# Routed experts in passes of 128 rows: four experts of 96 rows in three passes of column groups, with six weight slots

## The chip, the core and the metric

The kernel runs on one core of one Trainium2 chip. The metric is the device time of one execution in microseconds (us); the median of three runs is taken.

## What is computed

Two layers (DEPTH = 2) of a trunk on 512 tokens of width 1024, all in float32. Each layer runs four token mixers, projects and gates them, normalizes, and then adds a mixture of experts and a gated embedding. The change is in the mixture:

```python
def _moe(x2d, router_w, router_bias, w_gate, w_up, w_down, sh_gate, sh_up, sh_down):
    scores = sigmoid(x2d @ router_w)                              # 512 tokens, 64 experts
    _, top_idx = top_k(scores + router_bias, 8)
    top_w = top_s / top_s.sum(-1, keepdims=True) * 2.5
    # for each expert e, on the rows xs of its tokens:
    #   h = silu(xs @ w_gate[e]) * (xs @ w_up[e])                 # 1024 -> 256
    #   y = (h @ w_down[e]) * weight                              # 256 -> 1024
    # summed over the 8 experts of each token
    return routed + (silu(x2d @ sh_gate) * (x2d @ sh_up)) @ sh_down
ple = sigmoid(x @ ple_gate_w[i]) * (p[i] @ ple_w[i])
x = layer_norm(DN_ALPHA * x + ffn + ple, ln2_g[i], ln2_b[i])
```

## The kernel before

The program is a loop over the two layers (`prog`), and a layer is a row of phases with a barrier of all engines behind each: `build_mixers`, `build_routing`, `build_more_rounds`, `build_experts`, `build_finish`.

**Routing** writes, for each expert, the list of its tokens into a table in DRAM: 96 places (`SLOTS`) for each expert, `token_table[place, expert]`. The table is filled by 32 indirect DMAs of GpSimd (L1600), one behind the other. Meanwhile SyncE's queue loads the shared expert's weights, and then the weights of the first four routed experts into the ring of slots (L1586 to L1588); the phase ends when both are done. `build_more_rounds` handles experts with more than 96 tokens and is jumped over when there are none.

**Experts.** `build_experts` goes through the 64 experts in order, 96 rows each, whether or not the list is full. The weights of an expert (gate and up 2 MB, down 1 MB) lie in one of `EXPERT_RING = 4` slots. Each engine runs a loop over four experts at a time. For an expert e, TensorE does, in the order of `body` (from L1960): the two transposes of h (L1965) for e, then `gate_up` (L1956) for e + 1, `flip_x` (L1945, eight transposes of the gathered rows) for e + 2, then the down projection (L1976) for e. The stationary operand of the projections is the transposed activations, 128 x 96; the moving one is the weights, 512 columns at a time:

```python
ins = pe.matmul(bg[b][:, :].rearrange("p (a n) -> p a n", a=2), xgT[:, b, k, :], w_gu[:, j, :, k, :],
                start=k == 0, stop=k == 7)
```

So an expert has 8 matmuls for gate and up and 4 for down, each 512 columns wide. In the trace a float32 matmul stands as two records, a float32 transpose as one. ScalarE (L1992, L1996, L2004, L2011) and VectorE (L2023, L2027, L2040) take the results out of PSUM. GpSimd copies an expert's column of the token list (L1916) and gathers its 96 rows of x (L1920). SyncE's queue reloads the gate/up part of a slot when `gate_up` of its expert has ended (L1872), the down part when the down projection has ended (L1876), and stores the 96 x 1024 rows of y to DRAM (L1901), in this order for each expert. Near the end it also loads the first half of `ple_gate_w` (L1897).

**Finish.** `build_finish` multiplies x1 by the two halves of `ple_gate_w` (L2232, `pg` steps), p by `ple_w`, gathers the eight y rows of each token into a ring of `NB = 12` buffers (L2155), adds them up and normalizes. The second half of `ple_gate_w` is loaded at its start (L2134), and the second `pg` step waits for it (`ple_gate_in`).

In the mixers some matmuls are already placed in column groups of TensorE's array. The group of columns is the group of PSUM partitions that the output names. `y_bank` (L1429) uses four groups of 32 columns, L1443 and L1464 two groups of 64, L1466 and L1468 four tiles of 64 rows by 64 columns.

Of the kernel before, what the change touches and what calls it, by code (L numbers as in the profile page):

```python
# [19 lines left out]
F32 = mybir.dt.float32  # L20
I32 = mybir.dt.int32
# [4 lines left out]
P = 128  # L26
# [7 lines left out]
TOP_K = 8  # L34
# [11 lines left out]
EXPERT_RING = 4  # L46
# [1481 lines left out]
def build_routing(nc, ctx, T, layer, W, keep, sem):  # L1528
# [11 lines left out]
    sh_gu, sh_dn = sb("sh_gu", [P, 8, 512]), sb("sh_dn", [P, 2, 1024])  # L1540
# [29 lines left out]
    @block.sync  # L1570
    def _(eng):
        def load(dst, src, done):
            eng.dma_start(dst, src).then_inc(done, 16)

        rows = "(p k) n -> p k n"
        load(w_router[:, :, :], W["router_w"][layer].rearrange(rows, p=P), router_in)
        load(bias[:, :], W["router_bias"][layer].partition_broadcast(P), router_in)
        load(before[:, :], T["before"], tables_in)
        load(expert_code[:, :], T["expert_code"], tables_in)
        load(token_id[:, :], T["token_id"], tables_in)  # L1580
        load(sh_gu[:, :, 0:256], W["sh_w_gate"][layer].rearrange(rows, p=P), shared_gu_in)
# [7 lines left out]
        eng.wait_ge(weights_in, 16 * 3 * EXPERT_RING)  # L1589

# [205 lines left out]
def build_more_rounds(nc, T, layer, W, keep):  # L1796


    most = nc.values_load(keep["most"][0:1, 0:1], min_val=0, max_val=512)
    engines = (nc.sync, nc.scalar, nc.vector, nc.gpsimd, nc.tensor)  # L1800
    with nc.If(most > SLOTS):
        with nc.Fori(1, ROUNDS) as r:
            with nc.If(most > r * SLOTS):
                phase(nc, build_experts, T, layer, W, keep, r)
# [11 lines left out]
def expert_weights(W, layer, keep, e, j):  # L1816

    return [(keep["w_gu"][:, j, 0, :, :], W["exp_w_gate"][layer].rearrange("e (p k) n -> e p k n", p=P)[e]),
            (keep["w_gu"][:, j, 1, :, :], W["exp_w_up"][layer].rearrange("e (p k) n -> e p k n", p=P)[e]),
            (keep["w_dn"][:, j, :, :], W["exp_w_down"][layer].rearrange("e (k p) n -> e p k n", p=P)[e])]  # L1820


def build_experts(nc, ctx, T, layer, W, keep, r, sem):
# [5 lines left out]
    R = EXPERT_RING  # L1829
    first_round = isinstance(r, int)  # L1830
    prefix = "expert_" if first_round else "more_expert_"
# [15 lines left out]
    tokens_in, ple_in = sem("tokens_in"), sem("ple_gate_half_in")  # L1847
# [21 lines left out]
    def _(sp):  # L1869
# [18 lines left out]
        def body(e, i, j, left):  # L1888
            more = left == R
            if more or not first_round:  # L1890
                sp.wait_ge(gu_full, e + 1)
                load_gu(e + R if more else j, j)
                sp.wait_ge(y_full[1], e + 1)
                load_dn(e + R if more else j, j)
            if first_round and not more and j == 0:

                sp.dma_start(keep["ple_gate_half"][:, :, :],  # L1897
                             W["ple_gate_w"][layer].rearrange("(p k) n -> p k n", p=P)[:, :, 0:512]).then_inc(ple_in, 16)
# [7 lines left out]
        if first_round:  # L1906
            sp.wait_ge(ple_in, 16)
        else:
            for j in range(R):
                sp.wait_ge(gu_in[j], 32 * (n_exp // R + 1))  # L1910
                sp.wait_ge(dn_in[j], 16 * (n_exp // R + 1))
# [24 lines left out]
    def _(pe):  # L1936
# [23 lines left out]
        def body(e, i, j, left):  # L1960
# [3 lines left out]
            for k in range(2):  # L1964
                ins = pe.transpose(bh[:, k * SLOTS:(k + 1) * SLOTS], h[:, b, k * P:(k + 1) * P], ident[0:SLOTS, 0:SLOTS])  # L1965
# [78 lines left out]

def build_combination(nc, ctx, T, keep, sem):

    x = keep["x"]
    NB = 8
    rows = ctx.enter_context(nc.sbuf_tensor("combine_rows", [P, NB, 1024], F32))
# [39 lines left out]
def build_finish(nc, ctx, T, layer, W, keep, sem):  # L2089
# [8 lines left out]
    NB = 12  # L2098
# [5 lines left out]
    ple_w, ple_gate = sb("ple_w", [P, 2, 1024]), [keep["ple_gate_half"], sb("ple_gate_half", [P, 8, 512])]  # L2104
    p_nat, pT = sb("p_nat", [P, 4, 256]), sb("pT", [P, 2, 512])
    gate = sb("ple_sigmoid", [P, 4, 512])
    diag = sb("diag", [P, TOP_K, P])
    rows, w_now = sb("rows", [P, NB, 1024]), sb("w_now", [P, 4, 8])
    ln_g, ln_b = sb("ln_g", [P, 1024]), sb("ln_b", [P, 1024])
# [9 lines left out]
    ple_gate_in = sem("ple_gate_in")  # L2119
# [12 lines left out]
    def _(eng):  # L2132
# [5 lines left out]
        load(ple_gate[1][:, :, :], W["ple_gate_w"][layer].rearrange("(p k) n -> p k n", p=P)[:, :, 512:1024], ple_gate_in)  # L2138
# [8 lines left out]
    def _(pool):  # L2147
        y_rows = T["y_dram"].rearrange("e s d -> (e s) d")
        for i in range(4):
            for k in range(TOP_K):  # L2150
                n = i * TOP_K + k

                if n >= NB:
                    pool.wait_ge(added, n - NB + 1)
                pool.indirect_dma_start(rows[:, n % NB, :], None, y_rows,  # L2155
                                        bass.IndirectOffsetOnAxis(keep["pick_row"][:, i, k:k + 1], 0)).then_inc(row_in[n % NB], 16)
# [27 lines left out]
    def _(eng):  # L2184
# [7 lines left out]
        for step in plan:  # L2192
# [13 lines left out]
            elif kind == "rows":  # L2206
                i = a[0]
                for k in range(TOP_K):
# [3 lines left out]
                    dve(stt(x[:, i, :], rows[:, n % NB, :], w_now[:, i, k:k + 1], x[:, i, :], ALU.mult, ALU.add).then_inc(added, 1), added)  # L2212
# [13 lines left out]
    def _(eng):  # L2226
# [11 lines left out]
        for step in plan:  # L2238
# [9 lines left out]
            elif kind == "pg":  # L2248
                i, half = a
                if half:  # L2250
                    eng.wait_ge(ple_gate_in, 16)
# [12 lines left out]
            elif kind == "row_sums":  # L2264
                i = a[0]
                eng.wait_ge(diag_ready, TOP_K)
                for k in range(TOP_K):
                    n = i * TOP_K + k
                    eng.wait_ge(row_in[n % NB], 16 * (n // NB + 1))
                    for half in range(2):  # L2270
                        ins = mm(sums[half][:, :], diag[:, k, :], rows[:, n % NB, 512 * half:512 * half + 512],  # L2271
# [46 lines left out]
def prog(nc, W, T):  # L2318
    depth = W["w_in"].shape[0]
    T["alpha"] = (2 * depth) ** 0.25  # L2320
    with ExitStack() as ctx:
# [16 lines left out]
        with nc.Fori(0, depth) as layer:  # L2338
            phase(nc, build_mixers, T, layer, W, keep)
            with ExitStack() as shared:  # L2340
# [3 lines left out]
                keep["ple_gate_half"] = shared.enter_context(nc.sbuf_tensor("ple_gate_half", [P, 8, 512], F32))  # L2344
                with ExitStack() as ring:
                    keep["w_gu"] = ring.enter_context(nc.sbuf_tensor("expert_w_gu", [P, EXPERT_RING, 2, 8, 256], F32))
                    keep["w_dn"] = ring.enter_context(nc.sbuf_tensor("expert_w_dn", [P, EXPERT_RING, 2, 1024], F32))
                    phase(nc, build_routing, T, layer, W, keep)
                    build_more_rounds(nc, T, layer, W, keep)
                    phase(nc, build_experts, T, layer, W, keep, 0)  # L2350
# [36 lines left out]
```

## Time and profile before

| | us |
|---|---|
| median of 3 runs (3430.03 to 3439.28) | 3433.05 |
| the profiled execution | 3437.77 |
| its span, first to last instruction | 3436.3 |
| TensorE busy in the span | 3246.7 (94%) |
| VectorE, ScalarE, GpSimd busy | 886.0, 609.6, 523.3 |
| mean of DMA over the span | 197 GB/s |

The profiled execution is 4.7 us over the median. The expert stage of the first layer lies between 877 and 1606 us of the span, that of the second between about 2590 and 3320 us. TensorE's granted clock is given as a share of 2.4 GHz: 1.00 is 2.4, 0.50 is 1.2 GHz. A DMA share near 1 says that all 16 DMA engines had packets under way all the time.

### The profile page before, as it was taken

The page shows a single profiled execution, that of the slowest core. Times are in us where ns is not written, and L with a number is a line of the kernel's source. Part 1 is how long each engine was busy: PE and PEld are TensorE (multiplying, and loading weights), DVE is VectorE, ACT ScalarE, POOL GpSimd, SP SyncE. Part 2 cuts the span into 40 slices and gives each one's busy share as a digit, 9 for nine tenths or more (in the row PEclk, how much of TensorE's full clock was granted, in tenths as well). Part 3 has the DMA queues.
Part 4 walks back from the last instruction along what each step waited for, and adds up shares of the span by engine and source line. Part 5 has one row for each costly group of instructions (what it writes and reads, how often), then busy time and mean ns, then how long its engine had stood idle before and what let it go on. Part 6 is the DMA issues. An engine that isn't in the chain of part 4 may idle for free. (4 is left out here: it accounts for less than half of the span.)

```text
span 3436.3 us, 31747 instructions
## 1 busy us (share of the span) xinstructions
PE 3246.7 (94%) x10920; PEld 1580.1 (46%) x10920; DVE 886.0 (26%) x1638; ACT 609.6 (18%) x1328; POOL 523.3 (15%) x794
## 2 busy tenths in 40 slices
PE   8999998998799999998889999989988999999988
PEld 3555454465344444443345554544653444444433
DVE  2112554124111111111721125541241111111117
ACT  2122330101111111111121223301011111111111
POOL 1000264003101010011210002640031101010012
PEclk9999999999999999999999999999999999999999
DMA  7211423315699999996562114232166999999974
GB/s 141 74 49 62 83 62 56 98 37 215 227 337 347 343 351 353 345 352 241 184 116 74 49 62 83 62 63 91 37 215 239 344 343 353 342 350 352 339 255 167
DMA packets 245140, 677.83 MB, mean 197 GB/s; under 512 B 45920, under 2 KB 126464, under 8 KB 211968
## 3 DMA queue, kind: packets, MB, share of 16 engines
q1 hardware_dynamic: 216352, 583.63, 50.4%
q0 software_dynamic: 28672, 92.73, 10.2%
q8 instruction: 64, 1.05, 0.1%
q14 instruction: 52, 0.43, 0.0%
HBM read 614.46 MB, written 62.13 MB: 197 GB/s over the span
## 5 line engine op out<-in xcount | busy, mean ns | idle before, releaser
L1956 PE MATMUL expert_gu_bank<-expert_w_gu,expert_xgT 128*96 128x512 f32 x2048 | 903.1, 594 | 0.2
L1136 PE MATMUL act_bank<-xT,wring 128*128 128x512 f32 (+1 forms) x1728 | 770.0, 599 | 3.5 <-ACT work L727 1.4
L1956 PEld LDWEIGHTS expert_gu_bank<-expert_w_gu,expert_xgT 128*96 128x96 f32 x2048 | 324.4, 163 | 480.2 <-issue 480.2
L1136 PEld LDWEIGHTS act_bank<-xT,wring 128*128 128x128 f32 (+1 forms) x1728 | 322.4, 190 | 411.0 <-issue 406.4
L1976 PE MATMUL expert_y_bank<-expert_w_dn,expert_hT 128*96 128x512 f32 x1024 | 460.8, 592 | 0.8 <-ACT expert_hT L2004 0.8
L2027 DVE TENSOR_TENSOR expert_h<-expert_silu,expert_gu_bank 96x256 f32<-96x256 f32 x128 | 53.4, 418 | 864.5 <-ACT expert_silu L1996 864.5
L1976 PEld LDWEIGHTS expert_y_bank<-expert_w_dn,expert_hT 128*96 128x96 f32 x1024 | 160.6, 167 | 206.8 <-issue 205.6
L1916 POOL COPY expert_token_col<-expert_tokens 96x1 int32 (+1 forms) x128 | 23.0, 179 | 1171.8 <-PE expert_x_bank L1945 1145.8
L1996 ACT ACTIVATE expert_silu<-expert_gu_bank 96x256 f32<-96x256 f32 x128 | 48.5, 379 | 843.5 <-PE expert_gu_bank L1956 843.5
L2040 DVE COPY expert_y<-expert_y_bank 96x512 f32<-96x512 f32 x128 | 87.9, 687 | 375.1 <-PE expert_y_bank L1976 375.1
L1945 PEld LDWEIGHTS expert_x_bank<-ident,expert_xg 96*128 96x128 f32 x1024 | 134.2, 202 | 97.7 <-issue 64.0
L1945 PE MATMUL expert_x_bank<-ident,expert_xg 96*128 96x96 f32 x1024 | 132.2, 272 | 32.0 <-DMA expert_xg<-x_scratch,expert_token_col 32.0
L979 DVE SCALAR_TENSOR_TENSOR thm<-thm,dve_bank 128x512 f32<-128x512 f32 x64 | 44.1, 688 | 399.8 <-PE dve_bank L1136 398.3
L1920 POOL DMA_INDIRECT expert_xg<-x_scratch,expert_token_col x128 | 118.8, 928 | 103.3 <-POOL expert_token_col L1916 103.3
L1136 PE MATMUL act_bank<-wring,mixT 128*128 128x256 f32 x512 | 111.0, 379 | 3.2 <-issue 3.2
L2011 ACT COPY expert_y<-expert_y_bank 96x512 f32<-96x512 f32 x128 | 74.4, 581 | 221.0 <-PE expert_y_bank L1976 221.0
L517 POOL DMA_DIRECT2D work<-const_alibi_dram x2 | 1.1, 574 | 728.4 <-DVE cgT L970 728.4
L774 ACT ACTIVATE thm<-act_bank 128x512 f32<-128x512 f32 x64 | 38.1, 595 | 412.8 <-PE act_bank L1136 412.8
L1136 PEld LDWEIGHTS act_bank<-wring,mixT 128*128 128x128 f32 x512 | 97.1, 190 | 17.9 <-issue 4.8
L2155 POOL DMA_INDIRECT finish_rows<-y_scratch,pick_row x64 | 71.1, 1111 | 178.0 <-POOLq L2293 91.2
L2023 DVE COPY expert_xgT<-expert_x_bank 128x384 f32<-128x384 f32 x128 | 71.4, 558 | 37.3 <-PE expert_x_bank L1945 33.1
L2232 PE MATMUL finish_act_bank<-finish_ple_gate_half,x1T 128*128 128x512 f32 x128 | 61.7, 639 | 18.0 <-DMA finish_ple_gate_half<-in_ple_gate_w_dram 18.0
(335 smaller groups left out, 2954.5 us busy)
## 6 DMA issues: line engine op xcount, KB each, us to landing
expert_w_gu<-in_exp_w_gate_dram SPq DMA_DIRECT2D x128, 1024.0 KB, 10.3
expert_w_gu<-in_exp_w_up_dram SPq DMA_DIRECT2D x128, 1024.0 KB, 15.5
expert_w_dn<-in_exp_w_down_dram SPq DMA_DIRECT2D x128, 1024.0 KB, 9.1
wring<-in_w_in_dram SPq DMA_DIRECT2D x50, 1024.0 KB, 5.4
y_scratch<-expert_y SPq DMA_DIRECT2D x128, 384.0 KB, 8.9
wring<-in_w_branch_dram SPq DMA_DIRECT2D x12, 1024.0 KB, 5.0
wring<-in_w_out_dram SPq DMA_DIRECT2D x8, 1024.0 KB, 5.1
wring<-in_w_in_dram SPq DMA_DIRECT2D x18, 256.0 KB, 10.4
```

The lines of the kernel that those rows point to most:

```text
L1136: ins = mm(out, lhs, rhs, start=n == 0, stop=n == len(pairs) - 1)
L1920: pool.indirect_dma_start(xg[:, b, :], None, T["x1_dram"], bass.IndirectOffsetOnAxis(token_col[:, b:b + 1], 0)).then_inc(x_in[b], 16)
L1945: ins = pe.transpose(bx[n][:, k * SLOTS:(k + 1) * SLOTS], src, ident[0:SLOTS, 0:SLOTS])
L1956: ins = pe.matmul(bg[b][:, :].rearrange("p (a n) -> p a n", a=2), xgT[:, b, k, :], w_gu[:, j, :, k, :], start=k == 0, stop=k == 7)
L1976: ins = pe.matmul(by[n][:, :], hT[:, k, :], w_dn[:, j, k, 512 * n:512 * n + 512], start=k == 0, stop=k == 1)
L1996: act.activation(silu[:, j % 2, :], bg[j % 2][:, 0:256], ACT.Silu).then_inc(silu_done, 1)
L2011: act.copy(y[:, j % 2, 0:512], by[0][:, :]).then_inc(y_copied[0], 1)
L2023: dve.tensor_copy(xgT[:, j % 2, 4:8, :].rearrange("p a b -> p (a b)"), bx[1][:, :]).then_inc(x_copied[1], 1)
L2027: dve.tensor_tensor(h[:, j % 2, :], silu[:, j % 2, :], bg[j % 2][:, 256:512], ALU.mult).then_inc(h_ready, 1)
L2040: dve.tensor_copy(y[:, j % 2, 512:1024], by[1][:, :]).then_inc(y_copied[1], 1)
L2155: pool.indirect_dma_start(rows[:, n % NB, :], None, y_rows, bass.IndirectOffsetOnAxis(keep["pick_row"][:, i, k:k + 1], 0)).then_inc(row_in ...
L2232: ins = mm(out, lhs, rhs, start=n == 0, stop=n == len(pairs) - 1)
```

## The change

Four experts of 96 rows are 384 rows, which is three passes of 128. `pass_parts` says which experts a pass holds, and at which columns of the array: the first of three holds expert e in columns 0 to 63 and 64 to 95 and the first 32 rows of e + 1 in columns 96 to 127; the second holds 64 rows of e + 1 and 64 rows of e + 2; the third 32 rows of e + 2, then e + 3 in 32 and 64. Each part is a matmul of its own, with its expert's weights as the moving operand. Gathers, transposes, copies and stores of y take 128 rows. The order of TensorE's steps in a pass is that of an expert before. The program of a layer's 48 passes is written out, without loops. The ring has six slots for gate/up (the sixth holds the shared expert's weights in the routing phase, and is first loaded when the expert phase starts) and five for down; five experts are loaded in the routing phase instead of four. The token lists are loaded in six pieces, and VectorE makes the columns of indices from them. Both halves of `ple_gate_w` are loaded into slots 4 and 5 near the end of the expert phase. The finish phase uses the ring's memory and has 18 row buffers. The late rounds keep the old loop (`build_late_round`).

```diff
-EXPERT_RING = 4
+EXPERT_RING = 6
+DOWN_RING = 5
...
-        for j in range(EXPERT_RING):
+        for j in range(DOWN_RING):
             for dst, src in expert_weights(W, layer, keep, j, j):
                 load(dst, src, weights_in)
...
+def pass_parts(p):
+    first, e = p % 3, 4 * (p // 3)
+    if first == 0:
+        return [(e, 0, 64), (e, 64, 32), (e + 1, 96, 32)]
+    if first == 1:
+        return [(e + 1, 0, 64), (e + 2, 64, 64)]
+    return [(e + 2, 0, 32), (e + 3, 32, 32), (e + 3, 64, 64)]
...
+        for first, parts in enumerate((((0, 96, 0), (96, 32, 0)), ((0, 64, 32), (64, 64, 0)), ((0, 32, 64), (32, 96, 0)))):
+            for row, n, slot in parts:
+                sp.dma_start(lists[row:row + n, first, :], table[slot:slot + n]).then_inc(lists_in, 16)
...
+                if e + R < n_exp:
+                    for dst, src in expert_weights(W, layer, keep, e + R, e % R, 0)[0:2]:
+                        sp.dma_start(dst, src).then_inc(gu_in[e % R], 16)
+                elif e + R < n_exp + 2:
+                    half = e + R - n_exp
+                    sp.dma_start(keep["ple_gate"][half], ple_gate[:, :, 512 * half:512 * half + 512]).then_inc(ple_in, 16)
...
+            for k in range(8):
+                if k % 4 == 0:
+                    pe.wait_ge(x_copied[k // 4], p + 1)
+                for e, c, n in pass_parts(p):
+                    ins = pe.matmul(bg[b][c:c + n, :].rearrange("p (a n) -> p a n", a=2), xgT[:, b, k, c:c + n], w_gu[:, e % R, :, k, :],
+                                    start=k == 0, stop=k == 7)
...
+                for k in range(2):
+                    for e, c, m in pass_parts(p):
+                        ins = pe.matmul(by[n][c:c + m, :], hT[:, k, c:c + m], w_dn[:, e % D, k, 512 * n:512 * n + 512], start=k == 0, stop=k == 1)
...
-        load(ple_gate[1][:, :, :], W["ple_gate_w"][layer].rearrange("(p k) n -> p k n", p=P)[:, :, 512:1024], ple_gate_in)
...
-                if half:
-                    eng.wait_ge(ple_gate_in, 16)
```

TensorE in the expert phase, one expert before. The shape is output columns of the array by moving columns:

```order
L1965 MATMUL expert_h_bank<-ident,expert_h 128x96 x2
L1956 MATMUL expert_gu_bank<-expert_w_gu,expert_xgT 96x512 x8
L1945 MATMUL expert_x_bank<-ident,expert_xg 128x96 x8
L1976 MATMUL expert_y_bank<-expert_w_dn,expert_hT 96x512 x4
```

The same engine and place now: a body whose down projection belongs to a first pass of three and whose gate/up projection to the second; behind it the transposes of h and the beginning of the gate/up projection of the third pass (the pair of 32-column rows and the one of 64 come eight times in it):

```order
L2173 MATMUL expert_h_bank<-ident,expert_h 128x128 x2
L2162 MATMUL expert_gu_bank<-expert_w_gu,expert_xgT 64x512 x16
L2148 MATMUL expert_x_bank<-ident,expert_xg 128x128 x8
L2188 MATMUL expert_y_bank<-expert_w_dn,expert_hT 64x512
L2188 MATMUL expert_y_bank<-expert_w_dn,expert_hT 32x512 x2
L2188 MATMUL expert_y_bank<-expert_w_dn,expert_hT 64x512
L2188 MATMUL expert_y_bank<-expert_w_dn,expert_hT 32x512 x2
L2188 MATMUL expert_y_bank<-expert_w_dn,expert_hT 64x512
L2188 MATMUL expert_y_bank<-expert_w_dn,expert_hT 32x512 x2
L2188 MATMUL expert_y_bank<-expert_w_dn,expert_hT 64x512
L2188 MATMUL expert_y_bank<-expert_w_dn,expert_hT 32x512 x2
L2173 MATMUL expert_h_bank<-ident,expert_h 128x128 x2
L2162 MATMUL expert_gu_bank<-expert_w_gu,expert_xgT 32x512 x2
L2162 MATMUL expert_gu_bank<-expert_w_gu,expert_xgT 64x512
```

Twelve matmuls became 24 to 36 in a pass. In the first and third pass of three, tiles of 64 and of 32 columns alternate at every step of k; in the second all are of 64.

SyncE's queue at the end of the expert phase and the start of the finish phase, before:

```order
L1897 DMA ple_gate_half<-in_ple_gate_w_dram 128x8x512
L1901 DMA y_scratch<-expert_y 96x1024 x4
...
L2134 DMA finish_p_nat<-in_p_dram 128x4x256
...
L2134 DMA finish_ple_w<-in_ple_w_dram 128x2x1024
...
L2134 DMA finish_ple_gate_half<-in_ple_gate_w_dram 128x8x512
```

The same now (`expert_w_gu` is the memory that the halves and p share with the ring):

```order
L2111 DMA expert_w_gu<-in_ple_gate_w_dram 128x8x512
L2111 ISA
L2111 DMA expert_w_gu<-in_ple_gate_w_dram 128x8x512
L2116 DMA expert_w_dn<-in_exp_w_down_dram 128x2048
L2119 DMA y_scratch<-expert_y 128x1024 x4
...
L2338 DMA expert_w_gu<-in_p_dram 128x4x256
L2338 ISA
L2338 DMA expert_w_gu<-in_ple_w_dram 128x2x1024
```

The load of the second half moved from the finish phase to the last passes of the expert phase.

## Rows read from the trace of the kernel before

**Rows 1.** Busy time, granted clock and DMA in stretches of the expert stage

```profile
core 0: us, PE busy (x) PEld busy (x) DVE busy (x) ACT busy (x) POOL busy (x), PEclk, DMA share, GB/s
900.19:1591.52 691.33, 691.33 (x2076) 301.61 (x2075) 101.36 (x183) 107.19 (x244) 65.29 (x118) 1.00 0.99 342
```

**Rows 2.** Timeline of TensorE, one expert: start, us, instruction, count

```profile
900.19 7.03 PE L1956 MATMUL expert_gu_bank<-expert_w_gu,expert_xgT 128*96 128x512 f32 x16
907.06 1.02 PE L1945 MATMUL expert_x_bank<-ident,expert_xg 96*128 96x96 f32 x8
907.92 3.60 PE L1976 MATMUL expert_y_bank<-expert_w_dn,expert_hT 128*96 128x512 f32 x8
911.35 0.33 PE L1965 MATMUL expert_h_bank<-ident,expert_h 96*128 96x96 f32 x2
911.52 7.03 PE L1956 MATMUL expert_gu_bank<-expert_w_gu,expert_xgT 128*96 128x512 f32 x16
```

**Rows 3.** Timeline of TensorE in the mixers, column groups among full tiles

```profile
522.19 1.95 PE L1429 MATMUL y_bank<-work,uT 128*32 128x128 f32 x64
524.08 7.13 PE L1136 MATMUL act_bank<-xT,wring 128*128 128x512 f32 x16
531.14 1.15 PE L1443 MATMUL dve_bank<-odT,s5keep 128*64 128x64 f32 x32
...
588.90 0.66 PE L1464 MATMUL act_bank<-s5keep,odT 128*64 128x128 f32 x8
589.48 0.45 PE L1466 MATMUL act_bank<-work 64*64 64x128 f32 x8
```

**Rows 4.** Weight loads by the stationary operand's columns: duration ns min/median/max

```profile
L1429 PEld LDWEIGHTS y_bank<-work,uT x128: 106/110/110, 522.2 to 2236.9; 128*32 128x32 f32 x128
L1443 PEld LDWEIGHTS dve_bank<-odT,s5keep x192: 132/138/138, 531.1 to 2258.0; 128*64 128x64 f32 x192
L1956 PEld LDWEIGHTS expert_gu_bank<-expert_w_gu,expert_xgT x2048: 159/163/284, 878.8 to 3310.9; 128*96 128x96 f32 x187
L1136 PEld LDWEIGHTS act_bank<-xT,wring 128*128 128x128 f32 (+1 forms) x1728 | 322.4, 190 | 411.0 <-issue 406.4
```

**Rows 5.** Start of the expert stage, SyncE's queue, GpSimd and TensorE

```profile
826.15 1.65 SPq L1573 DMA_DIRECT2D expert_w_dn<-in_exp_w_down_dram  x1
869.34 0.35 SPq L1879 DMA_DIRECT2D expert_tokens<-token_table  x1
...
858.02 0.99 POOL L1600 DMA_INDIRECT token_table<-route_token_id,route_slot_id  x1 [0.30 <-issue]
872.10 0.18 POOL L1916 COPY expert_token_col<-expert_tokens 96x1 int32<-96x1 int32 x1 [13.09 <-DMA expert_tokens<-token_table]
...
877.22 1.54 PE L1945 MATMUL expert_x_bank<-ident,expert_xg 96*128 96x96 f32 x8 [17.38 <-DMA expert_xg<-x_scratch,expert_token_col]
```

**Rows 6.** Stretches of the routing phase, one of the finish phase, columns as in rows 1

```profile
810.00:820.00 10.00, 9.12 (x36) 4.94 (x35) 7.52 (x30) 5.03 (x4) 2.31 (x2) 1.00 1.02 423
820.00:830.00 10.00, 8.47 (x25) 4.19 (x26) 3.49 (x10) 1.45 (x4) 7.57 (x8) 1.00 1.01 404
...
840.00:850.00 10.00, 10.00 (x33) 4.93 (x32) 4.68 (x11) 0.76 (x2) 7.69 (x8) 1.00 0.94 354
850.00:860.00 10.00, 9.84 (x31) 4.66 (x29) 4.94 (x20) 0.76 (x2) 6.87 (x8) 1.00 0.03 6
...
1630.00:1640.00 10.00, 5.88 (x8) 2.54 (x9) 0.00 (x0) 0.00 (x0) 0.00 (x0) 0.53 1.03 408
```

**Rows 7.** Timeline of TensorE in the finish phase

```profile
1612.33 8.72 PE L2232 MATMUL finish_act_bank<-ple_gate_half,x1T 128*128 128x512 f32 x16 [6.10 <-PEq L2293]
...
1634.12 9.78 PE L2232 MATMUL finish_act_bank<-finish_ple_gate_half,x1T 128*128 128x512 f32 x16 [9.01 <-DMA finish_ple_gate_half<-in_ple_gate_w_dram]
1643.74 1.88 PE L2232 MATMUL finish_dve_bank<-finish_ple_w,finish_pT 128*128 128x512 f32 x4
1645.46 7.03 PE L2232 MATMUL finish_act_bank<-ple_gate_half,x1T 128*128 128x512 f32 x16
...
1696.96 13.90 PE L2271 MATMUL finish_row_sums<-finish_rows,finish_diag 128*128 128x512 f32 x32
```

**Rows 8.** A stretch with matmuls of 16 columns of the array, columns as in rows 1

```profile
1734.09:1740.20 6.11, 6.11 (x15) 1.45 (x16) 0.00 (x0) 0.00 (x0) 5.38 (x7) 1.00 1.12 275
...
L1136 PE MATMUL act_bank<-xT,wring 128*16 128x512 f32 x32 | 14.1, 592 | 2.0 <-DMA wring<-in_w_in_dram 1.4 <-ACT xT L661 0.7
```

More of the change, by code:

```diff
@@ L1803, in build_more_rounds @@
             with nc.If(most > r * SLOTS):
-                phase(nc, build_experts, T, layer, W, keep, r)
+                phase(nc, build_late_round, T, layer, W, keep, r)
                 phase(nc, build_combination, T, keep)
@@ L1889, in body @@
             more = left == R
[L1890 to L1898, printed above, removed]
+            sp.wait_ge(gu_full, e + 1)
+            load_gu(e + R if more else j, j)
+            sp.wait_ge(y_full[1], e + 1)
+            load_dn(e + R if more else j, j)
             for n in range(2):
@@ L1905, in _ @@
             sp.wait_ge(y_stored[n], 16 * (n_exp // 2 + 1))
[L1906 to L1911, printed above, removed]
+        for j in range(R):
+            sp.wait_ge(gu_in[j], 32 * (n_exp // R + 1))
+            sp.wait_ge(dn_in[j], 16 * (n_exp // R + 1))
     @block.gpsimd
@@ L2045, in build_combination @@
 def build_combination(nc, ctx, T, keep, sem):
     x = keep["x"]
-    NB = 8
-    rows = ctx.enter_context(nc.sbuf_tensor("combine_rows", [P, NB, 1024], F32))
+    NB = 4
+    rows = keep["w_gu"][:, EXPERT_RING - 1].rearrange("p a k n -> p (a k n)").rearrange("p (b n) -> p b n", b=NB)
     w_now = ctx.enter_context(nc.sbuf_tensor("combine_w", [P, 4, 8], F32))
@@ L2097, in build_finish @@
     keys_dve = [s for s in plan if s[0] == "pp"]
-    NB = 12
+    NB = 18
     def sb(name, shape, dt=F32):
         return ctx.enter_context(nc.sbuf_tensor("finish_" + name, shape, dt))
[L2104 to L2109, printed above, removed]
+    slot = [keep["w_gu"][:, n].rearrange("p a k n -> p (a k n)") for n in range(4)]
+    first, second = Region(slot[0], 4096), Region(slot[1], 4096)
+    ple_w, ln_g, ln_b, ple_gate = first.take(2, 1024), first.take(1024), first.take(1024), keep["ple_gate"]
+    p_nat, pT, gate = second.take(4, 256), second.take(2, 512), second.take(4, 512)
+    diag, w_now = sb("diag", [P, TOP_K, P]), sb("w_now", [P, 4, 8])
+    rows = [keep["w_dn"][:, n // 2, n % 2, :] for n in range(2 * DOWN_RING)] + [slot[2 + n // 4][:, 1024 * (n % 4):1024 * (n % 4) + 1024] for n in range(8)]
     stats, mv, rstd = sb("stats", [P, 12]), sb("mv", [P, 2]), sb("rstd", [P, 1])
@@ L2270, in _ @@
                     for half in range(2):
-                        ins = mm(sums[half][:, :], diag[:, k, :], rows[:, n % NB, 512 * half:512 * half + 512],
+                        ins = mm(sums[half][:, :], diag[:, k, :], rows[n % NB][:, 512 * half:512 * half + 512],
                                  start=k == 0, stop=k == TOP_K - 1)
@@ L2343, in prog @@
                 keep["x1T"] = shared.enter_context(nc.sbuf_tensor("x1T", [P, 8, 512], F32))
[L2344 to L2350, printed above, removed]
+                keep["w_gu"] = shared.enter_context(nc.sbuf_tensor("expert_w_gu", [P, EXPERT_RING, 2, 8, 256], F32))
+                keep["w_dn"] = shared.enter_context(nc.sbuf_tensor("expert_w_dn", [P, DOWN_RING, 2, 1024], F32))
+                keep["ple_gate"] = [keep["w_gu"][:, 4 + half].rearrange("p a k n -> p (a k n)").rearrange("p (k n) -> p k n", k=8) for half in range(2)]
+                phase(nc, build_routing, T, layer, W, keep)
+                build_more_rounds(nc, T, layer, W, keep)
+                phase(nc, build_experts, T, layer, W, keep)
                 phase(nc, build_finish, T, layer, W, keep)
```

180 lines of the change are left out of this document (167 added, 13 removed).

## The prediction

> **What bounds the kernel now.** I read the page's shares first, then the stretches, then TensorE's timeline in one period of the expert loop. In the whole stretch of steady experts TensorE has no idle time at all, at a granted clock of 1.00, while the DMA share is 0.99 at 342 GB/s [rows 1]. The two full numbers do not mean the same. 2076 records are 61 periods of 34 (16 for gate and up, 8 for down, 10 transposes) and 2 more, so a period is 691.33 / 61 = 11.33 us. The timeline explains it by TensorE alone: 16 records take 907.06 - 900.19 = 6.87 us, 0.429 us each, 24 of them 10.30 us, and the ten transposes 1.03 us [rows 2]. The DMA engines always have packets queued, but they can go faster: while TensorE asked for nothing, the same weight loads ran at 423 and 404 GB/s [rows 6]. So TensorE sets the 11.33 us, and memory stands not far behind: an expert moves 3 MB of weights and twice 384 KB of rows, 3.93 MB, which would take 9.3 to 9.7 us at those rates.
>
> **What the change does on TensorE.** It trades 64 periods in a layer for 48 passes. What a pass costs depends on what the array does with parts of 64 and 32 columns side by side. The mixers show this in small. In L1429, 64 records of 128 moving columns start at 522.19 and the next work starts at 524.08 [rows 3]. Alone, each would take 0.429 x 128/512 = 0.107 us, 6.87 us together. They took 1.89 us, so four groups of 32 columns really stream at once (16 rounds, 1.72 us), even in float32. The same holds for two groups of 64 in L1464: eight records in 0.58 us, four rounds of 0.107 [rows 3].
>
> The second thing to see is the rest: 0.17 us in L1429, 0.15 us in L1464. And the run of 16 full records between two groups takes 531.14 - 524.08 = 7.06 us where it takes 6.87 us among its like [rows 2, 3]. So each time the size of the tile changes, something of 0.15 to 0.19 us is lost. L1464 to L1466 shows that this isn't only a matter of the full array: there 128 x 64 tiles follow 64 x 64 ones. I split it by the weight loads, whose time falls by 0.027 us per 32 columns (190, 163, 138, 110 ns) [rows 4]: at a change the next load isn't done ahead, which costs 0.10, 0.05 and 0.03 us for 128, 64 and 32 columns, and 0.09 us are left for letting the old work run out. A run of 64-column tiles between two changes then costs 0.14 us more, one of 32-column tiles 0.12 us.
>
> Does a tile of another size in *other* columns also wait? No row shows it: in the mixers the tiles of both sizes cover the same columns. My forecast is that it does, since in every change here the weights of the new size, too, stay unloaded until the old work is out, which looks like a state of the whole array and not of a column group. This is the step on which everything rests. The Trainium skill (TensorEngine Tiling (Array Packing), Key Properties) says that changing the tiling mode, not just the tile, drains TensorE, and lists 128x64 and 128x32 as separate configurations; by that rule this change would drain twice at each step of k. The trace agrees for the changes that it has.
>
> **The sum.**
>
> - A mixed pass (first and third of three) has 12 steps of k, 8 for gate/up and 4 for down. At each step the 64-column part runs alone (two records, 0.86 us), then the pair of 32 (0.86 us), each with its change: 1.72 + 0.14 + 0.12 = 1.98 us, where a step before took 0.86. That is 1.12 us x 12 = 13.4 us for a pass. Going in and out of the full array for the transposes, twice in a pass, adds 0.09 + 0.10 us each time (the other changes are counted), 0.4 us. There are 32 mixed passes in a layer, 64 in all: 64 x 13.8 = +883 us.
> - A uniform pass (second of three) is 12 steps of 0.86 us as before, and two excursions from the full array at 0.14 + 0.19 us: +0.7 us, 32 times: +22 us.
> - The transposes take 128 rows for 96. Their records follow each other at the time of their weight load, whose 128 columns stay: 0.
> - 16 periods fewer in a layer: -32 x 11.33 = -363 us.
> - TensorE in the experts: 883 + 22 - 363 = +542 us. Three passes would take 25.2 + 12.0 + 25.2 = 62.4 us, where four experts took 45.3.
> - The longer rows in ScalarE's and VectorE's copies, the gather and store of 512 KB and SyncE's issues lie beside this: in the period the engines wait for TensorE. The DMA rate would fall to 15.7 MB / 62.4 us = 252 GB/s, so the fifth and sixth slots gain nothing. They would if TensorE were faster.
> - Start of the expert phase. SyncE issues six list DMAs for one; at 0.35 to 0.5 us each that is 2.3 us later than the 877.22 - 869.34 = 7.9 us of now [rows 5]. The 2 MB of the sixth expert's gate and up go out ahead of the first gather and share the engines with it. At 404 GB/s they would need 5 us, half of which may fall into the wait. I take +4 us a layer, bounds +2 and +8: +8 us.
> - The fifth expert's 3 MB in the routing phase need 7.5 us. Before, the loads ended at about 850 us and the phase waited for the scatter's last DMA, issued at 858.02 [rows 5, 6]. Covered, with a few us to spare; 0, or +2 a layer if the loads end later.
> - Finish. The second half of the embedding's gate weights is there when needed. The wait of 9.01 us goes, and the run behind it, which took 9.78 us as it began at the low clock (0.53 of full in the mean of the stretch with the wait), takes 7.03 [rows 6, 7]. From there to the row sums TensorE was without a gap, so all 11.8 us count. Late next are the eight row gathers of the first tile, 4 MB, behind some 2.5 MB of p, `ple_w` and the norm's rows: 16 us from 1613 us, when the second product ends at about 1632. Covered. -12 us a layer: -24 us.
>
> Together 542 + 8 - 24 = +526 us. The profiled execution took 3437.8 us, 4.7 over the median shown: 3964 against it, **3959 us** against the median.
>
> Bounds of this case. If the second load is hidden and only the 0.09 us are paid, a step is 1.90 us: 768 mixed steps x 0.08 = -61 us. If each change costs the full 0.19 us, it is 2.10: +92 us. With the small terms, 3890 to 4065 us.
>
> **Rivals.**
>
> - **The sizes stream side by side, each group for itself** (chance 0.12). For it: equal groups do, and 64 + 32 + 32 columns don't overlap. Against it: the loss at every change of size, and that no weights are loaded ahead over one. Then a pass costs 11.33 + 0.7 us, three 36.1 us. Memory takes over: 15.7 MB for four experts are 38.9 us at 404 GB/s, against 45.3 before: -6.4 x 32 = -205 us, with the small terms 3212 us. That is faster, and here six slots would pay. If DMA didn't get over the 347 GB/s of now (3.93 MB in 11.33 us), it would stay at 45.3 and give 3417. The point that decides: the change breaks even when a mixed step costs about 0.86 + (363 - 22 - 26 + 24 - 8) / 768 = 1.29 us. Side by side is 0.86, one after the other at least 1.72.
> - **One after the other, but without a loss at a change** (0.04). For it: the measured changes all touch columns that were busy, and disjoint ones may need no wait for the end. Against: what in the array would then hinder them from streaming at once? A step is 1.72 us: 64 x (12 x 0.86 + 0.4) + 22 - 363 = +345 us, with the small terms 3762 us.
> - **The clock falls too** (0.02). Only half the columns work at a time. At 1.2 GHz all streaming in the mixed passes doubles: 768 x 1.72 = +1320 us. Against it: a stretch of matmuls with 16 columns of the array kept the clock at 1.00 [rows 8], and the gaps here are 0.1 us.
> - Where TensorE is the bound, the engines beside it have slack of more than half a period, and I see no place where they would take over.
>
> The Trainium skill (TensorE: Matmul & The Clock Gate, Part 3) has 2.38 times for three column tiles of 32 columns; by that rule mixed sizes would run at once too if the tile's size made no difference, and the first rival would hold.
>
> **Chances.** The forecast 0.82, the rivals 0.12, 0.04 and 0.02. A difference under about 0.3% can't be told from none by a measurement. Faster by more: 0.12 (the first rival). Within it: 0.01, for a rival case held up by memory. Slower: 0.87. The range of 3890 to 4065 holds the forecast's case at about 0.95, so 0.78 in all. Widened by 10 us on each side, 3880 to 4075, it reaches the 8 in 10; the gap to the other cases is wide, and reaching further would only fill it.
>
> **What the changed profile would show.** In a mixed pass the gate/up run (24 matmuls, 48 records) takes 8 x 1.98 = 15.8 us on TensorE's timeline; starts of the 32-column records lie a full 1 us behind those of the 64-column ones, never within 0.1 us. In a uniform pass the run takes 7.0 us. The period of three passes is near 62 us, the DMA rate in the stage near 250 GB/s with a share well under 0.9, the clock 1.00. The expert stage is 1000 us a layer instead of 729. In the finish phase no wait for the gate weights, and the phase shorter by 12 us. The forecast is wrong if the three parts of a mixed step start within a few ns of each other: then the period is under 40 us and the DMA rate near 400. It is half wrong if a mixed step is near 1.72 us.

## The result and the profile after

The changed kernel takes 3984.5 us (median of four, 3980.4 to 3987.9) against 3436.2 us before: 1.160 times as long, with a 95% interval of 1.158 to 1.162. The forecast was 3959 us with a range of 3880 to 4075.

The timeline of TensorE in three passes after the change (start, us, instruction, count; a merged row has the name of its first shape):

```profile
1126.36 0.50 PE L2173 MATMUL expert_h_bank<-ident,expert_h 128*128 128x128 f32 x2
1126.79 15.95 PE L2162 MATMUL expert_gu_bank<-expert_w_gu,expert_xgT 128*64 128x512 f32 x48
1142.67 1.16 PE L2148 MATMUL expert_x_bank<-ident,expert_xg 128*128 128x128 f32 x8
1143.76 8.01 PE L2188 MATMUL expert_y_bank<-expert_w_dn,expert_hT 128*32 128x512 f32 x24
1151.70 0.50 PE L2173 MATMUL expert_h_bank<-ident,expert_h 128*128 128x128 f32 x2
1152.13 7.09 PE L2162 MATMUL expert_gu_bank<-expert_w_gu,expert_xgT 128*64 128x512 f32 x32
1159.15 1.16 PE L2148 MATMUL expert_x_bank<-ident,expert_xg 128*128 128x128 f32 x8
```

These answer to rows 2. The 48 records of a mixed gate/up projection take 1142.67 - 1126.79 = 15.88 us, 1.985 us for each of the eight steps of k. The 32 records of the uniform pass take 7.02 us: 0.88 us a step. A second tile of the same size costs nearly nothing; tiles of another size cost a second step.

The weight loads at the start of that mixed run show why, in the timeline of TensorE's weight loads:

```profile
1126.79 0.19 PEld L2162 LDWEIGHTS expert_gu_bank<-expert_w_gu,expert_xgT 128*64 128x64 f32 x2
1127.79 0.14 PEld L2162 LDWEIGHTS expert_gu_bank<-expert_w_gu,expert_xgT 128*32 128x32 f32 x4 [0.81 <-issue]
1128.77 0.19 PEld L2162 LDWEIGHTS expert_gu_bank<-expert_w_gu,expert_xgT 128*64 128x64 f32 x2 [0.84 <-issue]
```

The 32-column tiles lie in columns 64 to 127, which the 64-column tile doesn't use. Their weights are nevertheless loaded only 1.00 us after its first load, and 0.98 us later the next 64 follow. Two records of 0.429 us are 0.86 us; the rest, 0.14 and 0.12 us, is lost at each change.

The stretch from the start of the second gate/up projection of the first layer to the start of its last one, to be held against rows 1 (busy us and count of each engine, granted clock, DMA share, GB/s):

```profile
900.88:1859.56 958.68, 958.68 (x3397) 232.16 (x3397) 83.08 (x139) 88.76 (x184) 42.61 (x45) 1.00 0.66 246
```

TensorE is as full as before, at the same clock, and the DMA share fell to 0.66. Busy time alone would call it the same load. The count of records even rose, from 3.00 to 3.54 per us, as each now covers fewer columns of the array; that the stage gets less done, only the DMA rate tells (246 GB/s for 342).

Around the stage, the first transposes, and the first lines of the finish phase in TensorE's timeline (they answer to rows 5 and 7):

```profile
881.03 1.97 PE L2148 MATMUL expert_x_bank<-ident,expert_xg 128*128 128x128 f32 x8 [25.27 <-DMA expert_xg<-x_scratch,expert_token_col]
...
1893.86 9.14 PE L2435 MATMUL finish_act_bank<-expert_w_gu,x1T 128*128 128x512 f32 x16 [6.00 <-PEq L2494]
...
1906.90 7.03 PE L2435 MATMUL finish_act_bank<-expert_w_gu,x1T 128*128 128x512 f32 x16
1913.77 1.88 PE L2435 MATMUL finish_dve_bank<-expert_w_gu 128*128 128x512 f32 x4
```

The second product starts at once at 1906.90, in 7.03 us. From the first expert's transposes to the finish phase it is now 1893.86 - 881.03 = 1012.8 us; before, it was 1612.33 - 877.22 = 735.1 us [rows 5, 7]. That is +277.7 us in this layer, and +277.6 in the second: 555 us together, where the spans differ by 550. The other phases nearly cancel: +16 us between routing and the first expert, -23 us in the finish phase, and some +1.5 us in mixers and boundaries.

### The profile page after: what moved, and what is told of

Its sections match the earlier page's. It is cut to its first block and busy times, and to the rows that moved or that the text cites. A ratio compares the mean times of both kernels' runs of the same rounds, so it can differ in the third digit from the quotient of the medians.

```text
span 3986.3 us, 35077 instructions
## 1 busy us (share of the span) xinstructions
PE 3793.8 (95%) x13672; PEld 1428.8 (36%) x13672; DVE 849.3 (21%) x1556; ACT 570.1 (14%) x1200; POOL 471.6 (12%) x634
## 5 line engine op out<-in xcount | busy, mean ns | idle before, releaser
L2162 PE MATMUL expert_gu_bank<-expert_w_gu,expert_xgT 128*64 128x512 f32 (+1 forms) x4096 | 1248.8, 606 | 0.0
L2188 PE MATMUL expert_y_bank<-expert_w_dn,expert_hT 128*32 128x512 f32 (+1 forms) x2048 | 631.2, 606 | 0.9 <-ACT expert_hT L2212 0.9
L2162 PEld LDWEIGHTS expert_gu_bank<-expert_w_gu,expert_xgT 128*64 128x64 f32 (+1 forms) x4096 | 242.4, 122 | 933.0 <-issue 921.0
L2188 PEld LDWEIGHTS expert_y_bank<-expert_w_dn,expert_hT 128*32 128x32 f32 (+1 forms) x2048 | 120.2, 121 | 438.0 <-issue 425.6
L2247 DVE COPY expert_y<-expert_y_bank 128x512 f32<-128x512 f32 x96 | 66.4, 692 | 558.4 <-PE expert_y_bank L2188 558.4
L2148 PE MATMUL expert_x_bank<-ident,expert_xg 128*128 128x128 f32 x768 | 112.9, 291 | 48.0 <-DMA expert_xg<-x_scratch,expert_token_col 48.0
L2148 PEld LDWEIGHTS expert_x_bank<-ident,expert_xg 128*128 128x128 f32 x768 | 94.3, 194 | 126.8 <-issue 77.1
L2435 PE MATMUL finish_act_bank<-expert_w_gu,x1T 128*128 128x512 f32 x256 | 116.7, 610 | 12.0 <-PEq L2494 12.0
L2220 ACT COPY expert_y<-expert_y_bank 128x512 f32<-128x512 f32 x96 | 56.3, 586 | 301.1 <-PE expert_y_bank L2188 301.1
L1138 PE MATMUL act_bank<-work 128*128 128x128 f32 (+7 forms) x288 | 69.6, 363 | 5.6 <-DVE work L881 1.8
## 6 DMA issues: line engine op xcount, KB each, us to landing
expert_w_gu<-in_ple_gate_w_dram SPq DMA_DIRECT2D x4, 2048.0 KB, 13.4
```

The source lines that it names most:

```text
L1138: ins = mm(out, lhs, rhs, start=n == 0, stop=n == len(pairs) - 1)
L2148: ins = pe.transpose(bx[n][:, k * P:(k + 1) * P], src, ident[:, :])
L2162: ins = pe.matmul(bg[b][c:c + n, :].rearrange("p (a n) -> p a n", a=2), xgT[:, b, k, c:c + n], w_gu[:, e % R, :, k, :], start=k == 0, stop ...
L2188: ins = pe.matmul(by[n][c:c + m, :], hT[:, k, c:c + m], w_dn[:, e % D, k, 512 * n:512 * n + 512], start=k == 0, stop=k == 1)
L2220: act.copy(y[:, p % 2, 0:512], by[0][:, :]).then_inc(y_copied[0], 1)
L2247: dve.tensor_copy(y[:, p % 2, 512:1024], by[1][:, :]).then_inc(y_copied[1], 1)
```

## The experiments

Nine kernels were run. Where a ratio is given, it is to the kernel before on the same chip, with its 95% interval.

### The same tile everywhere

```diff
     if first == 0:
-        return [(e, 0, 64), (e, 64, 32), (e + 1, 96, 32)]
+        return [(e, 0, 32), (e, 32, 32), (e, 64, 32), (e + 1, 96, 32)]
     if first == 1:
-        return [(e + 1, 0, 64), (e + 2, 64, 64)]
-    return [(e + 2, 0, 32), (e + 3, 32, 32), (e + 3, 64, 64)]
+        return [(e + 1, 0, 32), (e + 1, 32, 32), (e + 2, 64, 32), (e + 2, 96, 32)]
+    return [(e + 2, 0, 32), (e + 3, 32, 32), (e + 3, 64, 32), (e + 3, 96, 32)]
```

> Every part of every pass is a tile of 32 columns (96 rows are three of them), nothing else is changed: four groups side by side, no change of size inside a projection. Theory (a change of tile size stops the array, equal sizes stream at once): a pass costs what the uniform pass of the changed kernel costs, 12.1 us, three 36.4 us, and memory takes over at 37 to 39 us (15.7 MB at 404 to 423 GB/s) instead of 62.8. That is -24 us x 32: about 3225 us, faster than the kernel before. Rival A (it is the number of parts or of experts in a step that costs, several moving streams of 512 columns can't be read at once): no gain, 3984 us or more. Rival B (groups work, but DMA does not get over its 350 GB/s): a period of 45 us, 3420 us.

Measured: 3164.9 us (3163.0 to 3166.4), ratio 0.920 (0.919 to 0.922). The same program with half as many matmuls again in its projections (48 in every pass, where there were 36, 24 and 36) is 820 us faster than the changed kernel, and 8% faster than the kernel before. TensorE's timeline in one pass:

```profile
1104.26 7.07 PE L2162 MATMUL expert_gu_bank<-expert_w_gu,expert_xgT 128*32 128x512 f32 x64
1111.27 1.16 PE L2148 MATMUL expert_x_bank<-ident,expert_xg 128*128 128x128 f32 x8
1112.36 3.64 PE L2188 MATMUL expert_y_bank<-expert_w_dn,expert_hT 128*32 128x512 f32 x32
1115.93 0.50 PE L2173 MATMUL expert_h_bank<-ident,expert_h 128*128 128x128 f32 x2
1116.36 7.07 PE L2162 MATMUL expert_gu_bank<-expert_w_gu,expert_xgT 128*32 128x512 f32 x64
```

Sixty-four records in 7.01 us: four moving streams of 512 float32 columns, from up to two experts' weights, are read at once. A pass is 12.10 us. Rival A fell: four parts take 7.01 us where two took 7.02 and one 6.87. It came out 60 us below the 3225 expected, since memory gave more than I had taken. The stage's stretch in this kernel:

```profile
1000.00:1400.00 400.00, 398.31 (x3494) 138.49 (x3490) 58.79 (x98) 61.49 (x130) 31.26 (x33) 1.00 1.02 421
```

It holds 421 GB/s. From the first transposes to the last record of the last down projection, 48 passes took 1479.26 - 886.85 = 592.4 us, 12.34 us each: TensorE's 12.10 and a little waiting. Rival B fell with it.

### Only the mixed passes in 32

The first and third pass as above, the middle one left at two tiles of 64.

> Only the mixed passes, first and third of three, are made of four tiles of 32; the middle pass keeps its two tiles of 64. Sizes now change only where the full array's transposes stand between anyway. Theory: the same time as with 32 everywhere, about 3225 us, within 10 us. If the loss is due to 64-column tiles as such, it is up to 32 passes x some us slower than with 32 everywhere.

Measured: 3174.1 us (3168.7 to 3177.5), ratio 0.923 (0.921 to 0.924). As expected it is within 10 us of 32 everywhere: passes of 64 and of 32 may follow each other, as long as the sizes don't alternate within a projection. The 9 us more don't come from the experts. In the two traces the expert stages differ by 1.1 and 0.7 us (592.4 and 591.9 us there, 591.3 and 592.6 here), and the second layer's mixers, which are the same code, by 7.8 us (774.8 and 782.5).

### Fewer changes, the same streaming

One size after the other, instead of both at every step of k:

```diff
-            for k in range(8):
...
-                for e, c, n in pass_parts(p):
-                    ins = pe.matmul(...)
+            for size in sizes:
+                for k in range(8):
+                    for e, c, n in pass_parts(p):
+                        if n == size:
+                            ins = pe.matmul(...)
```

and the same in the down projection within each bank. In this kernel TensorE also waits for all eight transposed blocks of x before the first step, not for four and four.

> The changed kernel with the loops turned over: in a mixed pass all steps of k of one tile size, then all of the other (for the down projection within each bank). Runs of one size in a mixed pass: 6 instead of 24, the streaming is the same and still one size after the other. Theory: 18 changes fewer at 0.134 us each (1.985 us for a step, less 4 records of 0.429 us, halved) in 64 passes: -154 us, about 3830 us. Rival (the loss is not bound to changes but to the steps): 3984 us. Rival (disjoint columns of another size do stream at once when they are not interleaved): much faster, under 3600 us.

The second edit reverses the order of the parts at every other step:

```diff
-                for e, c, n in pass_parts(p):
+                for e, c, n in pass_parts(p) if k % 2 else reversed(pass_parts(p)):
```

> The changed kernel with the parts of every second step of k in reverse order, so that neighbouring steps meet at the same tile size: 14 runs in a mixed pass instead of 24. Theory: 10 changes fewer x 0.134 us x 64 passes = -86 us, about 3899 us; with the runs by size this makes a line through three points. Rival (loss per step): 3984 us.

| runs of one size in a mixed pass | 24 | 14 | 6 |
|---|---|---|---|
| median, us | 3984.5 | 3909.3 | 3841.2 |
| expected | | 3899 | 3830 |

Both intervals lie clear of 3984.5 us (ratios 1.138, 1.136 to 1.140, and 1.118, 1.116 to 1.120). The times give 0.118 and 0.124 us for a change; the traces, free of the drift between runs of other phases, give more. A mixed gate/up run by size, with the parts turned, and the run behind each:

```profile
1114.69 14.07 PE L2165 MATMUL expert_gu_bank<-expert_w_gu,expert_xgT 128*32 128x512 f32 x48
1128.70 1.16 PE L2148 MATMUL expert_x_bank<-ident,expert_xg 128*128 128x128 f32 x8
```

```profile
1119.91 15.00 PE L2162 MATMUL expert_gu_bank<-expert_w_gu,expert_xgT 128*32 128x512 f32 x48
1134.84 1.16 PE L2148 MATMUL expert_x_bank<-ident,expert_xg 128*128 128x128 f32 x8
```

14.01 us with 2 runs, 14.93 with 9, 15.88 with 16: 0.13 us for each change between. So a mixed run has two parts, and this divides them. 32 records' time, 13.73 us, is streaming one size after the other, twice the 6.87 of a run of one size; some 2.1 us of the 15.88 are the changes. By size, 0.28 us of them are left. This run doesn't show, though, that disjoint columns wait when the sizes are not interleaved: in the traces TensorE starts the matmuls in the program's order (with 32 everywhere the four of a step within 0.02 us, the next four 0.45 us after the first), and here the whole 64-column run stands behind the 32-column run, so that only one matmul of each could have overlapped. That the sizes don't stream at once rests on the weight loads of the interleaved run.

### Splitting a matmul, without packing

```diff
-                ins = pe.matmul(bg[b][:, :].rearrange("p (a n) -> p a n", a=2), xgT[:, b, k, :], w_gu[:, j, :, k, :],
-                                start=k == 0, stop=k == 7)
+                for c in range(0, SLOTS, 32):
+                    ins = pe.matmul(bg[b][c:c + 32, :].rearrange("p (a n) -> p a n", a=2), xgT[:, b, k, c:c + 32], w_gu[:, j, :, k, :],
+                                    start=k == 0, stop=k == 7)
```

This is the kernel before, and the down projection is split in the same way.

> The kernel before with one edit: each 96-column matmul of an expert is three matmuls of 32 columns side by side, of the same expert and the same moving weights. Nothing is packed with another expert, the passes stay 64. Theory: the three stream at once, so splitting costs only the way in and out of the full array, twice an expert, 0.12 + 0.19 us each: +0.62 us x 128 = +79 us, about 3517 us. Rival (splitting into parts costs by itself, at each step): 12 steps x some tenths of a us more, 3600 us or over; in that case the gain with 32 everywhere would have another source.

Measured: 3512.1 us (3509.5 to 3523.3), ratio 1.022 (1.020 to 1.025). Its period in TensorE's timeline is 1113.59 - 1101.66 = 11.93 us, 0.60 us over the 11.33 of before, where 0.62 was expected:

```profile
1101.66 7.07 PE L1957 MATMUL expert_gu_bank<-expert_w_gu,expert_xgT 128*32 128x512 f32 x48
1108.65 1.13 PE L1945 MATMUL expert_x_bank<-ident,expert_xg 96*128 96x96 f32 x8
...
1113.59 7.07 PE L1957 MATMUL expert_gu_bank<-expert_w_gu,expert_xgT 128*32 128x512 f32 x48
```

Column groups by themselves cost the way in and out. So the gain with 32 everywhere comes from the packing, 48 passes for 64 experts, and from what lets memory follow it.

### What the six slots are worth

On the kernel with 32 columns everywhere, every reload is issued later, as four slots would allow:

```diff
-            for e in done:
-                if e + R < n_exp:
+            for e in (e - 2 for e in done):
+                if -1 <= e and e + R < n_exp:
...
-            for e in done:
-                if e + D < n_exp:
+            for e in (e - 1 for e in done):
+                if 0 <= e and e + D < n_exp:
```

> The kernel with 32 columns everywhere (3165 us), but with every reload issued two experts later for gate/up and one later for down, so that it runs ahead as far as four slots would let it; the sixth slot is not loaded at the start. Theory: with a DMA rate of 420 GB/s in its stage the transfers are the bound together with TensorE, and a reach of four experts (35 us) still keeps several MB queued: at most 20 us a layer slower, 3165 to 3205 us. Rival (the six slots carry the gain): the DMA share falls under 0.9 and the period of three passes grows by over 2 us, 3235 us or more.

Measured: 3284.7 us (3279.7 to 3300.5), ratio 0.957 (0.954 to 0.960). My theory fell, and the rival holds in its size: the earlier loads are worth 120 us here. Without them the packing still gains 153 us on the kernel before (3284.7 against 3438.0). But the share did not fall under 0.9, as the rival would have it. The stretch that stands above for 32 everywhere, in this kernel:

```profile
1000.00:1400.00 400.00, 368.18 (x3078) 129.93 (x3082) 52.16 (x87) 55.66 (x116) 27.54 (x29) 0.96 0.99 381
```

and its DMA share and rate in 40 slices of that stretch, 10 us each, first here and then for 32 everywhere:

```profile
DMA  9999999999999999998999999999999999999999
GB/s 344 425 390 358 320 371 337 423 345 422 326 424 320 415 352 416 388 388 321 383 413 354 425 419 403 381 384 387 413 362 400 379 422 352 388 369 421 338 392 372
```

```profile
DMA  9999999999999999999999999999999999999999
GB/s 420 422 421 418 422 420 419 421 422 424 419 419 422 422 420 420 418 419 423 421 418 418 424 417 421 423 419 419 422 420 424 417 421 420 420 422 423 420 419 421
```

With the early loads every slice stands at 417 to 424. Here the rate swings between 320 and 425 while the share reads 0.99, and once in every three passes TensorE waits for a load. SyncE's issues of that load and TensorE's run behind it:

```profile
1114.34 0.33 SPq L2106 DMA_DIRECT2D expert_w_gu<-in_exp_w_gate_dram  x1
1114.77 0.38 SPq L2106 DMA_DIRECT2D expert_w_gu<-in_exp_w_up_dram  x1
```

```profile
1128.23 8.77 PE L2160 MATMUL expert_gu_bank<-expert_w_gu,expert_xgT 128*32 128x512 f32 x64 [2.73 <-issue]
```

The second load lands 13.4 us after its issue, at 1128.14, and TensorE goes on 0.1 us later. It costs twice: 2.73 us of idling, and a run of 8.77 us for 7.07, at a granted clock of 0.81 in the mean, so partly at 1.2 GHz, where the other runs of the stage stand at 1.00. Over the whole stage three passes took about 41 us here and 37.0 with the early loads.

The reach in time is the point, and it is not the 35 us that I had taken for four experts. In a ring of four, the second expert of each group of four frees its slot only at the end of the second pass, and the expert that wants this slot begins in the pass after next. The trace has it issued 13.5 us ahead of its use (1114.77 to 1128.23), where with six slots every load between 1000 and 1240 us was issued 32 to 35 us ahead, and in the kernel before, with four slots and no packing, 32 us. The edit also shortens the reach of down by one expert and leaves out the sixth expert's early load; the runs don't separate the three, but the waits in the stage are this one.

### The second half of the gate weights, late again

The changed kernel, with the load moved back to the start of the finish phase and the wait in `pg` restored:

```diff
-                elif e + R < n_exp + 2:
+                elif e + R < n_exp + 1:
...
+        load(ple_gate[1], W["ple_gate_w"][layer].rearrange("(p k) n -> p k n", p=P)[:, :, 512:1024], second_half_in)
...
+                if half:
+                    eng.wait_ge(second_half_in, 16)
```

> The changed kernel, with one part undone: the second half of the embedding's gate weights is loaded at the start of the finish phase again, and the second product waits for it. Theory: the finish phase gets the wait of about 9 us and the cold start of the run behind it back, 11.5 us a layer as the traces differ (97.9 us before, 86.4 us after, first to last TensorE instruction), +23 us on 3984: about 4007 us. Rival (the finish phase was shortened by the 18 row buffers or the other memory): no difference, 3984 us.

Measured: 4022.1 us (4015.9 to 4028.4), 38 us over the changed kernel instead of 23. The wait is back in the timeline:

```profile
1927.16 9.98 PE L2437 MATMUL finish_act_bank<-expert_w_gu,x1T 128*128 128x512 f32 x16 [9.80 <-DMA expert_w_gu<-in_ple_gate_w_dram]
```

From the start of its first to that of its last TensorE instruction the finish phase takes 13.7 us more in the first layer (100.1 for 86.4) and 12.1 us more in the second: 26 us together. The two traces are 35 us apart; the other 9 lie in phases whose work the edit doesn't touch, 6 of them between routing and the first expert. By these numbers the term is confirmed, and the other 12 us of the 38 stay unexplained.

### The start of the expert phase

Two attempts. With 32 everywhere, the lists of the first pass first, the other four pieces behind the sixth expert's load:

> The kernel with 32 columns everywhere, with the two list pieces of the first pass ahead of the others, on a semaphore of their own, and the other four behind the load of the sixth expert's gate and up. Theory: the first gather starts 3 to 4 us earlier, as four issues of 0.4 to 1.8 us leave its path, and the gap from routing to the first expert falls from 31.5 us by as much; since the stage is at its DMA limit, not all of it shows: -3 to -8 us in all. Rival (the gather is held by the 2 MB that share the engines with it): no gain.

Measured: 3167.2 us (3159.2 to 3176.3), against 3164.9: no gain that can be told from the times. In the traces there is one. From the issue of the first list to TensorE's first transposes it took 886.85 - 872.05 = 14.8 us in the first layer and takes 886.95 - 874.65 = 12.3 now; in the second, 14.6 became 12.3. The gather is issued 4 us earlier, and then lands later, 8.3 us after its issue for 6.9. So about 5 us are gained in all, as the theory had it. The time doesn't show them, since the mixers, which are the same code, took 4.2 and 4.7 us more in this trace.

In the changed kernel, SyncE's queue waits for the first gather before it loads the sixth expert:

```diff
+        sp.wait_ge(x_in[0], 16)
         for dst, src in expert_weights(W, layer, keep, R - 1, R - 1, 0)[0:2]:
```

> The changed kernel; SyncE's queue waits for the first gather's end before it issues the sixth expert's gate and up (2 MB). Read in the trace, not in the time. Theory: of the 8 us by which the gap between routing and the first expert had grown, the 2 MB that share the DMA engines with the first gather hold about 3 us: from the gather's issue to TensorE's first transpose 7.3 us fall to about 4, the value of the kernel before. Rival (the gather is longer because it has 128 rows, or for another reason): it stays at 7 us.

This was run once, to be read in its trace. The gather is issued at 873.82 and TensorE starts at 878.00, 4.2 us later instead of 881.03 - 873.73 = 7.3:

```profile
873.82 0.99 POOL L2130 DMA_INDIRECT expert_xg<-x_scratch,expert_token_col  x1 [19.14 <-DVE expert_token_col L2236]
```

```profile
878.00 1.97 PE L2149 MATMUL expert_x_bank<-ident,expert_xg 128*128 128x128 f32 x8 [22.44 <-DMA expert_xg<-x_scratch,expert_token_col]
879.90 18.02 PE L2163 MATMUL expert_gu_bank<-expert_w_gu,expert_xgT 128*64 128x512 f32 x48
```

So the 2 MB do hold the gather by 3.1 us, and its 128 rows by themselves cost next to nothing: 4.2 us for 877.22 - 873.17 = 4.05 before. Half of it is lost again in the first layer: the first gate/up run takes 18.0 us instead of 16.6, at a granted clock of 0.88 in the mean where it had been 0.96. In the second layer that run is as long as before (16.6 us) and the gap is 3.5 us shorter (19.2 for 22.7).

## Why the prediction was right, step by step

- **What bounds.** TensorE, with memory behind it at 404 to 423 GB/s although the DMA share read 0.99 at 342. Right: with 32 columns everywhere a share of 1.02 came with 421 GB/s.
- **A mixed step.** Forecast 1.98 us, measured 1.985. The assumption on which all rested, that a tile of another size waits even in free columns, is seen in the weight loads, and the two kernels with fewer changes price it: 0.13 us for each, on top of streaming one after the other. One of the rows that it leaned on was told the wrong way round: from L1464 to L1466 it is 64 x 64 tiles that follow 128 x 64 ones [rows 3]. The loss of 0.15 us is there all the same. And the 0.12 us for a run of 32 columns was under the 0.17 that L1429 showed; the weight loads after the change show 0.12.
- **A pass.** Mixed 25.34 us, 14.0 more than an expert's period, forecast 13.8; uniform 12.13 us, 0.8 more, forecast 0.7. The step that was sized too small is the way through the full array. I had put the 128-row transposes at 0 and the way in and out at 0.4 us in a mixed pass; transposes and way together are 1.52 us where the ten transposes alone had been 1.03, 0.1 us more than forecast. Three passes took 62.8 us instead of 62.4; over the two layers the stage grew by 555 us, not 542.
- **The start of the expert phase.** Forecast +4 us a layer with bounds of 2 and 8; it was +7.9 and +8.1, from TensorE's last instruction of the routing phase (gaps of 25.3 and 22.7 us for 17.4 and 14.6), the second just over the bound. In the first layer the phases' boundary took 1.4 us more, the six list loads 3.6 (I had 2.3), and the gather, which shares the engines with the sixth expert's load, 3.2 (I had about 2); 0.4 came back, as the gather follows the indices sooner. This step was sized at half.
- **The fifth expert in the routing phase.** Covered, but not with the few us to spare that were forecast: in the first layer the scatter's last DMA lands at 857.5 us and the last load at 857.2. With 32 everywhere the same load landed 5 us behind the scatter (865.3 and 860.3) and was waited for.
- **The finish phase.** Forecast -12 us a layer, measured -11.5 and -11.6.
- **The six slots.** "The fifth and sixth slots gain nothing. They would if TensorE were faster": the second half is shown by the run with the late loads, 120 us. The first half wasn't tried on the changed kernel.
- **The rivals.** Sizes side by side: excluded by the weight loads. One after the other without loss: excluded by the two kernels with fewer changes. The clock stayed at 1.00.

The forecast was 25 us under the measurement, 13 from the stage, 8 from its start; the rest is smaller than what unchanged phases vary between kernels.

## What to carry to other kernels

Column groups of TensorE's array stream at once when their tiles are of one size, float32 included; so cut all parts to the smallest size that occurs, even if that takes more matmuls. Where sizes must differ, do all steps of one size before the other. And read the DMA rate beside its share: a share of 0.99 to 1.02 stood here beside 342, 381 and 421 GB/s, and earlier loads were what closed the difference between the last two, once TensorE was out of the way. Count the reach of a prefetch in us, from the issue of a load to its first use, and not in slots: where work straddles passes, one slot in four came free only 13.5 us ahead.

## What was not expected

- Memory gave 421 GB/s steadily through a stage of float32 matmuls, with gathers and stores among the loads. That is the 423 GB/s which the kernel before reached for 10 us in its routing phase [rows 6].
- The reach of the prefetch is worth 120 us where I had expected at most 40. What counted was the tightest load, 13.5 us ahead of its use, and not the four experts of the ring.
- The mixers' code is the same in all these kernels, yet from one kernel's trace to another a phase of them moves by up to 10 us. So differences under that, between kernels with different memory layouts, say nothing about an edit elsewhere.
